# A recurrent block's first 24 short-convolution pieces: six on unnormed tokens, eight behind the norm, 26 ahead of the first projection

**Profiler page.** The page is one execution under the profiler, slowest core; times in us unless marked ns, Lnnn a source line. Parts: engine busy times, 40 slices in busy tenths (PEclk is TensorE's granted clock), DMA queues, the critical chain, the costliest instruction groups (busy, mean ns, idle before and its releaser), DMA issues.

```text
span 1939.9 us, 30074 instructions; the slowest of 8 cores (1930.1 to 1939.9 us)
## 1 busy us (share of the span) xinstructions
PE 1865.3 (96%) x11582; PEld 1131.9 (58%) x11582; DVE 1068.8 (55%) x1183; ACT 744.5 (38%) x814; POOL 109.0 (6%) x177
## 2 busy tenths in 40 slices
PE   0899999999999999999999999999999999999997
PEld 0555455555566666666666656556565565656565
DVE  4888788888751111123564454563546546354557
ACT  5568797878860110101224313222131221313244
POOL 0000000000000000000000000000000000000025
PEclk9999999999999999999999999999999999999999
DMA  9986845136363344446384444435344342544404
GB/s 268 263 230 138 157 134 109 23 66 109 66 127 77 66 81 93 69 84 117 87 138 79 75 78 75 76 55 97 67 84 80 66 87 49 104 71 82 70 18 174
DMA packets 40173, 193.63 MB, mean 100 GB/s; under 512 B 3936, under 2 KB 16480, under 8 KB 20832
## 3 DMA queue, kind: packets, MB, share of 16 engines
q0 software_dynamic: 18432, 132.65, 39.2%
q1 hardware_dynamic: 21600, 59.05, 9.5%
HBM read 315.94 MB, written 8.39 MB: 167 GB/s over the span
## 4 chain that ended last, share of the span: by engine, by line
PE 91%; DMA 3%; DVE 2%; ACT 2%; issue 1%; SPq 1%; POOL 0%; DVEq 0%; ACTq 0%; POOLq 0%
PE ps L664 31%; PE ps L419 17%; PE ps L684 13%; PE ps L500 11%; PE ps L454 9%; PE ps L620 6%; PE ps L716 2%; PE ps L520 1%; DMA xm<-xmT 1%; DMA xT<-xpT 1%; DMA slab<-w_inp 1%; PE ps L538 1%; PE ps L634 1%; SPq L1487 1%; DVE xr L1398 0%
## 5 line engine op out<-in xcount | busy, mean ns | idle before, releaser
L664 PE MATMUL ps<-h2T,slab 128*128 128x342 bf16 x4128 | 600.6, 307 | 0.0
L664 PEld LDWEIGHTS ps<-h2T,slab 128*128 128x128 bf16 x4128 | 399.9, 97 | 200.5 <-issue 2.9
L684 PE MATMUL ps<-gated,slab 128*128 128x512 bf16 x1152 | 250.1, 379 | 0.0
L454 PE MATMUL ps<-hT,slab 128*128 128x342 bf16 (+1 forms) x1456 | 226.6, 310 | 4.7 <-ACT sb_c L802 2.1
L1385 DVE TENSOR_TENSOR xr<-ps,xr 128x1024 f32<-128x1024 f32 x144 | 172.2, 1220 | 97.5 <-PE ps L684 97.5
L419 PE MATMUL ps<-hT,slab 128*128 128x342 bf16 x1488 | 223.2, 308 | 0.0
L1353 DVE SCALAR_TENSOR_TENSOR acv<-upv,par_s,acv 128x1024 f32<-128x1024 f32 x88 | 112.8, 1281 | 194.7 <-ACT acv L994 194.6
L454 PEld LDWEIGHTS ps<-hT,slab 128*128 128x128 bf16 x1456 | 142.8, 98 | 87.1 <-issue 8.0
L684 PEld LDWEIGHTS ps<-gated,slab 128*128 128x128 bf16 x1152 | 112.8, 98 | 134.6
L419 PEld LDWEIGHTS ps<-hT,slab 128*128 128x128 bf16 x1488 | 144.8, 97 | 73.4
L1353 DVE SCALAR_TENSOR_TENSOR acg<-upg,par_s,acg 128x1024 f32<-128x1024 f32 x88 | 112.8, 1281 | 117.8 <-ACT acg L994 117.7
(11 more groups left out here) (143 smaller groups left out, 1821.0 us busy)
## 6 DMA issues: line engine op xcount, KB each, us to landing
slab<-w_up POOLq DMA_DIRECT2D x44, 1024.0 KB, 8.4
slab<-w_inp POOLq DMA_DIRECT2D x36, 1024.0 KB, 10.1
slab<-w_dn POOLq DMA_DIRECT2D x22, 1024.0 KB, 10.2
xt<-xw SPq DMA_DIRECT2D x16, 1024.0 KB, 9.6
xm<-xmT SPq DMA_DIRECT2D x16, 514.0 KB, 15.3
xs<-xmT SPq DMA_DIRECT2D x48, 171.0 KB, 7.1
xf<-xpT SPq DMA_DIRECT2D x16, 512.0 KB, 17.4
wst<-w_lx SPq DMA_DIRECT2D x8, 1024.0 KB, 13.3
```

What stands on the lines that cost most here:

```text
L454: last = pe.matmul(ps[:, bk, 0:c1 - c0], lhsT=wv[:, k, w0:w0 + 128], rhs=hT[:, k, c0:c1], start=(k == 0), stop=(k == KC - 1))
L664: last = pe.matmul(ps[:, 3 * wi + g, 0:GW], lhsT=wv[:, k, wi * 128:wi * 128 + 128], rhs=h2T[:, g, k, :], start=(k == 0), stop=(k == KC - 1))
L684: last = pe.matmul(ps[:, d0 + nb, :], lhsT=wd[cl // 2][:, cl % 2, m * 128:(m + 1) * 128], rhs=gated[H % 2][:, cl, nb * 512:(nb + 1) * 512] ...
```

**Timings so far.**

| what | value |
|---|---|
| median of 3 runs | 1940.76 us (1940.32 to 1942.4) |
| the profiled execution's own time | 1941.53 us |
| its span on the slowest core (core 6) | 1939.9 us |
| spans of the 8 cores | 1930.1 to 1939.9 us |
| granted TensorE clock, mean by core | 0.994 to 0.998 |
| PE busy in the span | 1865.3 us (96%) |
| DVE busy | 1068.8 us (55%) |
| ACT busy | 744.5 us (38%) |

**Task.**

```python
def rmsnorm(x, g):
    y = x * lax.rsqrt(jnp.mean(x * x, axis=-1, keepdims=True) + EPS)
    return y * g

h = rmsnorm(x, g_mix)
p = h @ w_in                    # lru_x, lru_gate, sc_b, sc_c, sc_v, gate_lru, gate_sc
xc = causal_dwconv(lru_x, lru_conv_w) + lru_conv_b
y_lru = rg_lru(xc, ...)         # block-diagonal gates, then a linear recurrence over time
y_lru = (gelu(lru_gate) * y_lru) @ lru_w_out
y_sc = (sc_b * causal_dwconv(sc_c * sc_v, sc_conv_w)) @ sc_w_out
merged = sigmoid(gate_lru) * y_lru + sigmoid(gate_sc) * y_sc
x = x + merged @ w_o
h = rmsnorm(x, g_ffn)
u = causal_dwconv(h @ ffn_w_up, ffn_conv_w)
x = x + (silu(u[..., :D_FF]) * u[..., D_FF:]) @ ffn_w_down
out = rmsnorm(x, g_final)
```

**Patch.** Six pieces (c and v of block 0) are multiplied on `hT` that holds the tokens times the weight of the norm but without its root, written as each chunk lands; the root enters afterwards, as its square (`row2`) on the product of c and v. The squares are added in pairs by VectorE and summed over partitions by TensorE pair by pair between these matmuls. Then `hT` is written again, normed, and six pieces follow it in all banks, with two more joining at chunk 6. Twelve pieces stand behind them, so 26 are ahead of `lx_project(0)` and not 17; within the units there are 45 and not 54. Slab 0 is issued ahead of the own tokens' end. Of window 0's 16 casts ScalarE now has 12 and not 8, `wsq` has four buffers, most of window 0's squares wait for the normed chunks, and the scaling of the weight blocks 2 and 3 on VectorE moves behind `lx_scale(0)`. Cut to its core:

```diff
-NSTART = 5
+NRAW = 6
+NCHASE = 14
+NHEAD = 24
+
+HEAD_BANK = (0, 1, 2, 3, 4, 7, 0, 1, 2, 3, 4, 7, 5, 6, 3, 4, 7, 5, 6, 0, 1, 2, 3, 7)
...
-    rest = list(SC[NSTART:])
-    pre = [[rest.pop(0) for _ in range(7)], [rest.pop(0) for _ in range(5)], [rest.pop(0)]]
+    rest = list(SC[NCHASE:])
+    pre = [[rest.pop(0) for _ in range(12)], [rest.pop(0)]]
     plan = [[[], [], []] for _ in range(NU)]
-    for i in range(24):
-        for _ in range(2 if i in (6, 14) else 1):
-            plan[i][0].append(rest.pop(0))
+    for i in range(23):
+        plan[i][0].append(rest.pop(0))
         if i < 22:
             plan[i][1].append(rest.pop(0))
-        if i in (0, 5, 9, 13, 18):
-            plan[i][1].append(rest.pop(0))
-        if i == 0:
-            plan[i][2].append(rest.pop(0))
     assert not rest
...
-                if n == THREE:
+                if n < NHEAD - NCHASE:
+                    before = max(m for m in range(NCHASE + n) if HEAD_BANK[m] == bk)
+                    name, cnt = evac_count(SC[before])
+                    pe.wait_ge(evac[name], cnt)
+                elif n < NHEAD - NCHASE + 2:
+                    before = max(m for m in range(NHEAD) if HEAD_BANK[m] == bk)
+                    name, cnt = evac_count(SC[before])
+                    pe.wait_ge(evac[name], cnt)
+                elif n == THREE:
                     pe.wait_ge(lx_copied, 8)
-                elif n >= 2:
+                else:
                     name, cnt = evac_count(PIECES[n - (3 if n > THREE else 2)])
                     pe.wait_ge(evac[name], cnt)
...
-                pe.wait_ge(cv_done, 2)
+                pe.wait_ge(z_done, 6)
                 pe.wait_ge(wacc_done, KC - 1)
...
-                    pe.wait_ge(scc_out, 2)
+                    pe.wait_ge(scc_out, 9)
                 elif i == 1:
-                    pe.wait_ge(scc_out, 3)
-                    pe.wait_ge(cv_done, 1)
+                    pe.wait_ge(cv_done, 8)
...
-            pe.wait_ge(macc_done, KC - 1)
+            def own_sums(t, first, last):
+
+                for b in range(2):
+                    mm = pe.matmul(ps[:, 5 + b, :], lhsT=onesf[:, :], rhs=t[:, 512 * b:512 * b + 512], start=first, stop=last)
+                    if last:
+                        mm.then_inc(result, 1)
+                return mm
+
+            def halo_sums(t, first, last):
+                return pe.matmul(ps[:, 2, 400:404], lhsT=onesf[:, :], rhs=t, start=first, stop=last)
+
+            def head_matmul(n, k):
+
+                key, w0 = sc_slab(SC[n])
+                c0, c1 = sc_cols(SC[n])
+                last = pe.matmul(ps[:, HEAD_BANK[n], 0:c1 - c0], lhsT=slab_view(key, 16)[:, k, w0:w0 + 128], rhs=hT[:, k, c0:c1],
+                                 start=(k == 0), stop=(k == KC - 1))
+                if k == KC - 1:
+                    last.then_inc(result, 1)
+
             pe.wait_ge(const_done, 8)
-            for b, n in enumerate((512, 512, 4)):
-                pe.matmul(ps[:, 5 + b, 0:n], lhsT=onesf[:, :], rhs=sacc0[:, 512 * b:512 * b + n],
-                          start=True, stop=True).then_inc(result, 1)
-
             wait_slab(("in", 8))
-            wv0 = slab_view(("in", 8), 16)
             for k in range(KC):
+                pe.wait_ge(*part_done(raw_cast_v, raw_cast, k))
+                for n in range(NRAW):
+                    head_matmul(n, k)
+                q = k // 2 - 1
+                if k % 2 == 1 and q >= 0:
+                    pe.wait_ge(macc_done, q + 1)
+                    own_sums(sq0[2 * (q % 2)], q == 0, False).then_inc(msum_done, 1)
+            pe.wait_ge(msq_done, KC - 1)
+            own_sums(sq0[2], False, False)
+            pe.wait_ge(halo_acc, 7)
+            halo_sums(sm[:, 76:80], True, False)
+            halo_sums(sq0[2][:, 1024:WM], False, False)
+            pe.wait_ge(msq_done, KC)
+            own_sums(sq0[3], False, True)
+            halo_sums(sq0[3][:, 1024:WM], False, True).then_inc(result, 1)
+
+            for k in range(KC):
+                if k == 0:
+                    wait_slab(("in", 9))
                 pe.wait_ge(h_done, k + 1)
-                for n in range(NSTART):
-                    c0, c1 = sc_cols(SC[n])
-                    w0 = sc_slab(SC[n])[1]
-                    last = pe.matmul(ps[:, n, 0:c1 - c0], lhsT=wv0[:, k, w0:w0 + 128], rhs=hT[:, k, c0:c1],
-                                     start=(k == 0), stop=(k == KC - 1))
-                    if k == KC - 1:
-                        last.then_inc(result, 1)
-            for p in PRE[0] + PRE[1]:
+                for n in range(NRAW, 12):
+                    if k == 0:
+                        name, cnt = evac_count(SC[n - NRAW])
+                        pe.wait_ge(evac[name], cnt)
+                        if HEAD_BANK[n] == 2:
+                            pe.wait_ge(mrs2_done, 2)
+                    head_matmul(n, k)
+                if k == 6:
+                    wait_slab(("in", 10))
+                    pe.wait_ge(mrs2_done, 2)
+                    for kk in range(k):
+                        for n in range(12, NCHASE):
+                            head_matmul(n, kk)
+                if k >= 6:
+                    for n in range(12, NCHASE):
+                        head_matmul(n, k)
+            for p in PRE[0]:
                 piece(p)
             lx_project(0)
             lx_project(1)
-            piece(PRE[2][0])
+            piece(PRE[1][0])
             pe.wait_ge(gw_in, 32)
             for i in range(NU):
                 pe.wait_ge(xcb_done, i + 1)
                 if i >= 1:
                     pe.wait_ge(tanh_done, 2 * i)
                 else:
-                    pe.wait_ge(cv_done, 2)
+                    pe.wait_ge(rs0_out, 1)
                 gate_matmul(i, 0)
...
+                elif k >= 5:
+                    act.wait_ge(wacc_done, k - 4)
+                elif k >= 2:
+
+                    act.wait_ge(h_done, KC - 1)
+                dst = wacc if k == 0 else wsq[k % 4]
                 act.activation(out=dst[:, :], in_=xf[b][:, :], func=AF.Square).then_inc(wsq_done, 1)
-                if k % 2 == 0:
+                if k == 6:
+
+                    act.wait_ge(z_done, 3)
+                if k % 4 != 1:
                     act.activation(out=xT[:, k, :], in_=xf[b][:, :], func=AF.Copy).then_inc(x_cast, 1)
...
-                if k >= 3:
-                    act.wait_ge(macc_done, k - 2)
-                dst = sacc0[:, 0:WM] if k == 0 else sq0[k % 2][:, :]
-                act.activation(out=dst, in_=xm[k][:, :], func=AF.Square).then_inc(msq_done, 1)
+                if k >= 4:
+                    act.wait_ge(msum_done, k // 2 - 1)
+                    act.wait_ge(halo_acc, k // 2 - 1)
+                act.activation(out=sq0[2 * ((k // 2) % 2) + k % 2][:, :], in_=xm[k][:, :], func=AF.Square).then_inc(msq_done, 1)
+                if k % 4 == 1:
+                    act.activation(out=hT[:, k, :], in_=xm[k][:, :], func=AF.Copy, scale=colp(P_G1 + k)).then_inc(raw_cast, 1)
+            for n in range(2):
+                read_piece(SC[n], HEAD_BANK[n])
             act.wait_ge(const_done, 8)
-            act.wait_ge(result, RESULT_NO[("bc0", 0)])
-            act.activation(out=ps[:, 5, :], in_=ps[:, 5, :], func=AF.Ln, scale=1.0 / D, bias=sm[:, 72:73]).then_inc(mln_done, 1)
-            act.wait_ge(result, RESULT_NO[("bc0", 2)])
-            act.activation(out=own_row(512, WM), in_=own_row(512, WM), func=AF.Ln, scale=1.0 / D,
-                           bias=sm[:, 72:73]).then_inc(mln_done, 1)
-            act.wait_ge(mln_done, 2)
-            act.activation(out=own_row(0, WM), in_=own_row(0, WM), func=AF.Exp, scale=-0.5).then_inc(mrs_done, 1)
+            for b, t in enumerate((ps[:, 5, :], ps[:, 6, :], ps[:, 2, 400:404])):
+                act.wait_ge(result, RESULT_NO[("bc0", b)])
+                act.activation(out=t, in_=t, func=AF.Ln, scale=1.0 / D, bias=sm[:, 72:73]).then_inc(mln_done, 1)
+            act.wait_ge(mln_done, 3)
+            act.activation(out=v2(row[:, 0:1024]), in_=ps[:, 5:7, :], func=AF.Exp, scale=-0.5).then_inc(mrs_done, 1)
+            act.activation(out=row[:, 1024:WM], in_=ps[:, 2, 400:404], func=AF.Exp, scale=-0.5).then_inc(mrs_done, 1)
+            read_piece(SC[2], HEAD_BANK[2])
+            act.activation(out=v2(row2[:, 0:1024]), in_=ps[:, 5:7, :], func=AF.Exp, scale=-1.0).then_inc(mrs2_done, 1)
+            act.activation(out=row2[:, 1024:WM], in_=ps[:, 2, 400:404], func=AF.Exp, scale=-1.0).then_inc(mrs2_done, 1)
             chunk_squares(0)
             chunk_squares(1)
             scale_weights(0)
             scale_weights(1)
+            sc_acc(0)
             chunk_squares(2)
-            for n in range(3):
-                read_piece(SC[n], n)
+            for n in range(9, 12):
+                read_piece(SC[n], HEAD_BANK[n])
             chunk_squares(3)
-            sc_acc(0)
-            for k in range(4, 9):
+            chunk_squares(4)
```

(157 more changed lines are left out.)

11 lines of the change are left out of this document (5 added, 6 removed).

**Outcome.** The kernel now needs 1.3% more time.

| what | before | changed |
|---|---|---|
| runs, us | 1939.7 to 1942.4 | 1965.4, 1966.0, 1968.0 |
| ratio to before, 95% interval | | 1.0132, 1.0112 to 1.0152 |
| the profiled execution's own time | 1941.53 us | 1967.97 us |
| its span on the slowest core | 1939.9 us | 1966.4 us (core 1) |

The change makes the kernel 26 us slower. Executions in which cores of one or both dies were held at a lower granted clock than the others show, such as two of the changed kernel (2312.8 and 2319.2 us, four cores near 0.82), are left out of every time here.

A forecast was written before the change was run, and what follows sets the result against it. Past the first projection's start the kernel was taken as bound by TensorE. From 1940.8 us, 15 us were saved by the projection's effective start and 6 us lost in the units: 1931.8, said as 1931 us, range 1921 to 1941.

The forecast's parts named there:

- The raw pieces and the paired sums "done near 47 us": Raw-token stage on TensorE: six pieces, 13.9 us, and nine pairs of FP32 sums, 15.5 us, finished near 47 us.
- slab 0's landing at 16 us: Start of the kernel: slab 0, sharing the DMA engines with the own tokens, lands near 16 us, from 15.35 us a slab.
- Roots and normed chunks: After the raw stage: roots some 3 us, then sixteen normed chunks at 1.28 us, with evacuations between, until 73 us.
- Tokens beside slab 0: Start of the kernel: slab 0 shares the DMA engines with the own tokens; only slab 0's landing near 16 us was given.
- Window 0's sums near 106 us, 15 us saved: Before the first projection: fourteen chunks squared, cast and summed after the normed chunks, about 32 us; projection effectively starts near 106 us.
- I take 4 us off for the first unit, and 2 us for the later units: Units after the projection: 4 us lost to one more weight block scaled and two fewer pieces, 2 us to lost fillers.
- The other side: Slab 3, loading only after piece 11, and window chunks stall TensorE 8 us; units return 9 us: 1943 us; slower 0.10.

**Why the prediction was wrong.**

Predicted was 1931 us (the sum gave 1931.8), 9 to 10 us faster; measured was 1966 us, 26 us slower. The main cause has two halves, and the runs showed each alone. The new start of the kernel, its head, delays the root of the norm by 19 us (first normed chunk at 62.5 us, 43.1 before), and window 0's sums with it. And the nine pieces moved ahead of the projection are missed in the units. With the changed head and the 17 pieces ahead of the kernel before, the time was 1957.4 us; with the old head and 26 pieces ahead it was 1956.6 us; both together make 1966 us. Of the 34 us between the forecast and the median core (9 us less forecast, 24.5 us more measured), 20 lie in window 0's sums and 13 in the units.

- **The raw pieces and the paired sums "done near 47 us": the step that failed first.** I added 13.9 us of pieces and 15.5 us of FP32 sums to slab 0's landing at 16 us, as if PE alone paced them. The landing was right (PE's wait for it ended at 15.2 us). But the stage ended at 60 us. The squares had two pairs of buffers, released by PE's sums, and every fourth cast stood behind the squares on ScalarE, so squares, pair adds, pieces and sums ran in a loop: ScalarE waited 18.3 us for PE's sums. The stop and go also came with a lower clock: some pairs took 3.35 us and not 1.88. With the adds given to VectorE and one pair of sums left, the root came 14 us earlier and the kernel took 1957.6 us. So the loop and the eight pairs of sums that it added are together worth 8 us of the 26; no run parts them.
- **Roots and normed chunks.** Taken as 3 us and 23 us, they were 2 us (60.1 to 62.2) and 21 us. This held.
- **The second slab: a term that the sum did not have.** Slab 1 is issued when the tokens have landed, and came at 55.5 us. In the changed kernel the root was later still, so it cost nothing. With VectorE's adds and the first normed chunk at 48.5 us PE stood 10.2 us for it. The forecast had PE behind the chunks from 50 us on.
- **Tokens beside slab 0.** I priced slab 0 but not its cost to the tokens, which landed at 40.3 and not 34.0 us. With VectorE's adds and 17 pieces ahead, window 0's sums were still 6.3 us later than before. That the tokens are the reason is argued from the sizes alone, as no run puts slab 0 back behind them.
- **Window 0's sums near 106 us, 15 us saved: the largest miss, 20 us.** They ran at 126 us. Window 0's squares on ScalarE wait for the normed chunks, the last of which was written at 83.4 us and not 73, and window 0's part took 43 us behind it and not 33. The 33 us were right for the arithmetic: with the same late root and 17 pieces ahead it took 31 us. In the changed kernel VectorE stood 10.4 us before the reads of three late pieces, which its program has between the adds of window 0, and PE came to these pieces late. At the projection's start the nine pieces had just been paid for: 21.4 us later than before, for 20.9 us of work. The head had gained nothing by then.
- **"I take 4 us off for the first unit, and 2 us for the later units": the second miss, 13 us.** The sum took it that nine pieces fewer shorten the units by 20.9 us less 6. They shortened the stretch from the sums to the merge by 2.1 us (452.9 to 450.8). With the old head they shortened it by 9.4 us, while PE's idle gaps behind the projection's start grew from 7.0 to 15.3 us. What a piece left there was in the main time in which PE waited, and behind some of the waits a stretch at half clock.

The timeline of VectorE in the changed kernel shows the first unit (start us, us, engine, line, operation, idle before), and the chain of waits the load in it:

```profile
146.00 4.28 DVE L1216 TENSOR_SCALAR wlx<-wst,par_s 128x256 bf16<-128x256 f32 x16
155.09 2.19 DVE L1216 TENSOR_SCALAR wlx<-wst,par_s 128x256 bf16<-128x256 f32 x8 [4.82 <-DMA wst<-w_lx]
157.20 1.28 DVE L1198 SCALAR_TENSOR_TENSOR xc<-ab,par_s,xc 128x1024 f32<-128x1024 f32 x1
...
162.37 0.69 DVE L1205 CAST xcb<-xc 128x1024 bf16<-128x1024 f32 x1 [0.17 <-DVE xc L1198]
```

```profile
148.31 6.68 DMA wst<-w_lx
```

VectorE scales weight blocks 3 and 4, of which block 3 was scaled ahead of the projection before, waits 4.82 us for the load of block 5, and only then does the three taps and the cast that unit 1's gates need. PE, with two pieces where it had four, meets this on its own timeline:

```profile
150.28 7.07 PE L516 MATMUL ps<-xT,wlx 128*128 128x512 bf16 x32
163.32 1.01 PE L536 MATMUL ps<-xcb,gwa_s 128*128 128x512 bf16 x2 [5.98 <-DVE xcb L1205]
164.13 4.61 PE L471 MATMUL ps<-hT,slab 128*128 128x342 bf16 x16
```

It waits 5.98 us, and the piece after it takes 4.61 us in the place of 2.3. The load is late because block 5 goes into the buffer of block 3, which is free only when block 3 has been scaled. In both kernels that scale block 3 ahead of the projection (the old head with 26 pieces ahead, the changed head with 17) PE's longest wait for such a cast is 1.1 and 1.3 us. So a part of what the changed kernel loses here belongs to the moved scaling and not to the missing pieces, and no run parts the two. The pieces have a loss of their own: with the old head, where the scaling had not moved, giving two pieces back to unit 0 alone (24 ahead) brought 1956.6 us down to 1948.7 us.

- **The clock: a term that the sum did not have.** Stretches of the changed kernel (length us, PE, PEld, DVE and ACT busy, POOL, granted clock, DMA share, GB/s):

```profile
20.00:40.00 20.00, 15.23 (x58) 7.24 (x57) 8.93 (x14) 8.11 (x8) 0.18 (x1) 0.88 0.96 321
...
60.00:80.00 20.00, 16.38 (x95) 9.95 (x94) 17.76 (x16) 12.42 (x26) 0.00 (x0) 0.83 0.83 231
...
120.00:140.00 20.00, 14.97 (x55) 6.24 (x54) 13.14 (x22) 12.26 (x14) 0.00 (x0) 0.83 0.61 159
...
160.00:180.00 20.00, 14.99 (x68) 7.47 (x69) 17.86 (x32) 8.98 (x10) 1.96 (x3) 0.83 0.98 249
```

The last three of these in the kernel before:

```profile
60.00:80.00 20.00, 18.30 (x127) 12.09 (x125) 16.32 (x20) 10.21 (x13) 0.54 (x1) 1.00 1.00 261
...
120.00:140.00 20.00, 19.86 (x118) 11.18 (x116) 18.81 (x38) 15.89 (x18) 0.00 (x0) 1.00 0.96 259
...
160.00:180.00 20.00, 19.86 (x104) 9.84 (x103) 19.11 (x24) 19.18 (x20) 0.00 (x0) 1.00 0.46 131
```

A mean of 0.83 in 20 us is 6.8 us at 1.2 GHz and the rest at 2.4 GHz. Each of these three drops stands at a wait: for the root, for window 0's sums, for unit 1's convolution. In all PE worked 27.4 us at half clock up to the merge, where it was 5.6 us; by half of the difference this lost some 11 us, an estimate. The Trainium skill, "TensorE: Matmul & The Clock Gate", section "HAM oscillation — how this bites in real kernels", tells of a kernel that falls back to the half rate at every wait for a DMA between short bursts of matmuls; the trace agrees in part, as PE fell back behind some of its waits here and not behind all.

- **The other side** was priced at 1943 us, with slab 3 stalling PE by 8 us and 9 us given back in the units. Its direction was right and both its mechanisms appeared: slab 3 cost 3.7 us, the units gave back 18.8 of their 20.9 us. It lacked the late root and the clock.

Open: the loop against the added sums, the moved scaling against the missing pieces, and slab 0's part in the late tokens, as said above. With 24 pieces ahead and the old head 8 us are still lost, and no run says in which of the thinner units. The effect of the half clock was worked out from the traces and not tested by a run of its own.

**What to carry to other kernels.**

Filling an engine's idle start with work taken from later pays only if that work is not what covers waits later on: count what the place it leaves will wait for, and not only what the place it enters has free. When a reduction is moved into the stream of the engine that also does the products, and its result releases the buffers of the stage that feeds it, price the loop of all engines, not the busiest of them. An engine that reads results in its program's order stands before a late one, whatever it could add meanwhile: here VectorE stood 10.4 us so, with window 0's sums waiting behind. A short wait on TensorE costs its own length and can bring a stretch at half clock behind it: here some 11 us by estimate, beside 16 us more of idle gaps behind the projection's start.

**What was not expected of the hardware.**

- FP32 sums of 512 columns cost 1.88 us a pair at full clock and 3.35 us at half, among BF16 products of 343 columns at 0.15 us each: nine such pairs took 19.2 us, more than the 13.9 us of six pieces at 2.32 us.
- A weight slab issued beside the tokens landed after 13 to 15 us on the eight cores, about as fast as one behind them (15.35 us before), and the tokens' last chunk came 6.3 us later in that kernel.
- With the old head and 26 pieces ahead, all eight cores had the same wait of 3.3 us in unit 1. On seven of them a half-clock stretch of 3.4 or 6.8 us stood at it, on the eighth none, and with two pieces put back the wait and every such stretch went. Shorter waits had one too: the kernel before had a granted clock of 0.91 in 80 to 100 us, at a wait of 2.1 us for ScalarE.
